# Gate stores spread to one per slot, and six top-16 choices moved to a later stage, in a fused encoder-block kernel

**Profile.** One profiled execution on the slowest core, in us unless ns is written; L12 is line 12 of the kernel. 1 busy time (PEld: TensorE's weight loads), 2 busy tenths in 40 slices (PEclk: granted clock), 3 DMA queues, 4 the chain that ended last, 5 costly groups with the idle time before them and its releaser, 6 DMA issues.

```text
span 3305.9 us, 39137 instructions
## 1 busy us (share of the span) xinstructions
PE 2882.4 (87%) x13536; PEld 2502.0 (76%) x13536; DVE 2238.4 (68%) x2997; ACT 846.8 (26%) x996; POOL 1821.9 (55%) x1093
## 2 busy tenths in 40 slices
PE   7999989999999888787979788888849888998886
PEld 6887878787788878787878787787847677777774
DVE  5017744413504888797978788888859778888889
ACT  1013400101012323232323222332313333433332
POOL 5666645464652756657483838474757453543431
PEclk9999999999999999998999999999979899999998
DMA  5222372232235998888889798989878999999996
GB/s 199 102 91 94 109 258 81 109 133 89 86 105 196 319 319 316 292 315 284 319 268 347 244 350 279 336 289 333 294 278 343 358 361 384 396 372 371 373 378 255
DMA packets 231975, 861.49 MB, mean 261 GB/s; under 512 B 56273, under 2 KB 135249, under 8 KB 138961
## 3 DMA queue, kind: packets, MB, share of 16 engines
q0 software_dynamic: 96256, 402.90, 34.7%
q1 hardware_dynamic: 88944, 400.58, 32.2%
q10 hardware_dynamic: 46688, 57.03, 4.9%
HBM read 809.97 MB, written 50.46 MB: 260 GB/s over the span
## 4 chain that ended last, share of the span: by engine, by line
PE 34%; DVE 15%; issue 15%; POOL 13%; DMA 10%; DVEq 9%; ACTq 2%; ACT 1%; POOLq 1%; SPq 0%
POOL gate_d L619 9%; PE psum L1195 4%; PE psum L1197 4%; PE psum L1196 4%; PE psum L1416 3%; DMA ring<-peer_v 3%; PE psum L1417 3%; PE psum L1418 3%; DVE lo L1013 3%; DVE vg L1024 3%; PE psum L1215 3%; PE psum L1217 3%; PE psum L1216 3%; DMA work<-peer_u,work 2%; DMA work<-products,work 2%
## 5 line engine op out<-in xcount | busy, mean ns | idle before, releaser
L1389 PE MATMUL psum<-src_high,hi 128*128 128x384 f32 x2048 | 734.9, 359 | 215.0 <-DVE lo L1013 208.1
L508 ACT ACTIVATE hi<-ring 128x1024 fp32r<-128x1024 f32 x512 | 533.1, 1057 | 1300.5 <-PE psum L1391 898.3
L1013 DVE TENSOR_TENSOR lo<-ring,hi 128x1024 fp32r<-128x1024 f32 x512 | 620.1, 1222 | 266.9 <-ACT hi L508 235.6
L1391 PE MATMUL psum<-src_high,lo 128*128 128x384 f32 x2048 | 712.0, 348 | 0.0
L1390 PE MATMUL psum<-src_low,hi 128*128 128x384 f32 x2048 | 711.9, 348 | 0.0
L1389 PEld LDWEIGHTS psum<-src_high,hi 128*128 128x128 f32 x2048 | 405.6, 198 | 276.7 <-DVE lo L1013 217.2
L619 POOL DMA_INDIRECT gate_d<-work x256 | 560.7, 2190 | 78.0 <-issue 78.0
L1416 PE MATMUL psum<-hi,ab_high 128*128 128x512 f32 x1024 | 413.1, 403 | 124.0 <-DVE lo L1013 83.9
L592 POOL TENSOR_TENSOR w_low<-ring,w_high 128x1024 fp32r<-128x1024 f32 x160 | 400.2, 2501 | 23.5 <-issue 0.3
L1417 PE MATMUL psum<-lo,ab_high 128*128 128x512 f32 x1024 | 407.3, 398 | 0.0
L1418 PE MATMUL psum<-hi,ab_low 128*128 128x512 f32 x1024 | 406.6, 397 | 0.0
(11 more groups left out here) (201 smaller groups left out, 3858.4 us busy)
## 6 DMA issues: line engine op xcount, KB each, us to landing
ring<-u_units SPq DMA_DIRECT2D x128, 1024.0 KB, 7.1
ring<-peer_v SPq DMA_DIRECT2D x128, 1024.0 KB, 9.5
ring<-w_units SPq DMA_DIRECT2D x79, 1024.0 KB, 4.8
products<-mid ACTq DMA_DIRECT2D x32, 768.0 KB
gate_d<-big ACTq DMA_DIRECT2D x16, 1024.0 KB, 14.3
big<-gate_d SPq DMA_DIRECT2D x24, 512.0 KB, 12.7
big<-products SPq DMA_DIRECT2D x24, 512.0 KB, 14.3
vg<-x_tok ACTq DMA_DIRECT2D x4, 1024.0 KB, 8.2
```

Of the source, the lines that this page charges most:

```text
L508: act.activation(hi4[:, slot % 4, :], wslot[slot // 2][:, half * HALF:(half + 1) * HALF], ACT.Copy).then_inc(hi_done, 1)
L1013: dve.tensor_tensor(lo4[:, slot // 2, half, :], wslot[slot // 2][:, half * HALF:(half + 1) * HALF], hi4[:, slot % 4, :].bitcast(F32), ALU. ...
L1389: pe.matmul(dst, wh, src_high[:, kt, P:SEQ], start=(kt == 0), stop=False)
L1391: mm = pe.matmul(dst, wl, src_high[:, kt, P:SEQ], start=False, stop=(kt == KT - 1))
```

**Starting point.**

| | us |
|---|---|
| median of 3 runs (lowest, highest) | 3308.37 (3302.57, 3309.13) |
| the profiled execution | 3307.74 |
| its span, first to last instruction | 3305.9 |
| first-table stage, head 0 to the first matmul of the second | 1062 to 2461 |
| second-table stage's matmuls | 2461 to 3275 |

**Task.**

```
q  = (x @ w_pq)                       # per head: two halves of 128
s1, s2 = q[0] @ keys1.T, q[1] @ keys2.T          # 128 scores each
v1, i1 = top_k(s1, 16);  v2, i2 = top_k(s2, 16)
cand   = v1[:, None] + v2[None, :]               # 256
vs, ci = top_k(cand, 16)
expert = i1[ci // 16] * 128 + i2[ci % 16]        # of 16384
gates  = softmax(vs)
act    = gelu(peer_u[expert] . x)
y     += sum over the 16 of gates * act * peer_v[expert]    # 8 heads
```

**Patch.**

1. POOL stores one gate column per slot: side 0 in slots 8 to 23, side 1 in slots 24 to 31 and, its second half, in slots 0 to 7 of the next head. The last head first stores the 8 left over from the head before, then its own two per slot as before.
2. The choices of tile 1 for heads 2 to 7 leave q3 of the first stage's heads 1 to 6, and are made in the second stage, in its heads 0 to 5: in slots 1, 3, ... 15 (head 0: slots 10, 13, ... 31). Those of tile 1's heads 0 and 1 stay. Their scores come to a buffer of their own, `late`, in `big`, by a load on SP ahead of each four chunks. DVE's pieces, with their drains, and ACT's exponential are the same code.
3. With three choices per head the loads of scores change order and buffer on SP, and the counts in the waits follow.

```diff
+        late = big[:, 5 * D:6 * D]
+        late_cp = late[:, 0:256]
...
+            def fetch_heads(g, last=False):
+                sp.wait_ge(keys_used, 3 * g + 2)
+                fetch_keys(0, 3 * HEADS + g)
+                load_chunk(4 * g + 1)
+                sp.wait_ge(keys_used, 3 * g + 3)
+                fetch_keys(1, HEADS if last else g + 1)
+                load_chunk(4 * g + 2)
+                load_chunk(4 * g + 3)
+                if not last:
+                    sp.wait_ge(keys_used, 3 * g + 5)
+                    fetch_keys(1, 2 * HEADS + g + 1)
+                    load_chunk(4 * g + 4)
...
+            def four_chunks(r, keys):
+                if keys:
+                    sp.wait_ge(late_used, r)
+                    sp.dma_start(late_cp, keys_g[:, bass.ds(HEADS + 2 + r, 1), :].rearrange("p a n -> p (a n)")
+                                 ).then_inc(late_landed, 16)
...
@@ u_slots and v_slots on ACT
-                    if k % 8 == 7 and not (last and k == 31):
-                        softmax(4 * g + k // 8 + 1)
+                    if k % 8 == 7 and (k < 31 or first):
+                        softmax((1 if first else 3 * g + 2) + k // 8)
...
+                    if choosing and k == (27 if first else 13):
+                        softmax(SOFT_U + h)
...
@@ first_tile on POOL
-                    if k == 16:
+                    if k == (16 if last else 24):
                         pool.wait_ge(staged_s[1], g + 1)
-                        if not isinstance(g, int) or g >= 1:
+                        if not first:
                             pool.wait_ge(scattered[1], 16 * K * g)
-                    if 8 <= k < 24:
+                    if k < 8 and not first:
+                        scatter(1, 8 + k)
+                    if last and 8 <= k < 24:
                         side, j = (k - 8) // 8, 2 * (k % 8)
                         scatter(side, j)
                         scatter(side, j + 1)
+                    elif 8 <= k < 24:
+                        scatter(0, k - 8)
+                    elif k >= 24 and not last:
+                        scatter(1, k - 24)
...
@@ u_slots and v_slots on DVE
-                    elif not last:
-                        choose(4 * g + 4, 0, piece, 1, g)
+                    elif first:
+                        choose(4, 0, 32, piece, 1, 1)
...
+                    if choosing and first and k >= 10 and (k - 10) % 3 == 0:
+                        choose(SOFT_U + h, 0, 16 * (h + 1), (k - 10) // 3, 1, h + 2, True)
+                    if choosing and not first and k < 16 and k % 2:
+                        choose(SOFT_U + h, 0, 16 * (h + 1), k // 2, 1, h + 2, True)
```

More of the change, by code:

```diff
@@ L232, in build @@
         keys_seen = sem("keys_seen")
+        late_landed = sem("late_landed")
+        late_used = sem("late_used")
         zeros_set = sem("zeros_set")
@@ L308, in _, with load_chunk @@
                 sp.wait_ge(key_stored[n], 16 * 8)
-            fetch_keys(0, 0)
+            fetch_keys(1, 0)
+            sp.wait_ge(keys_used, 1)
             fetch_keys(1, 2 * HEADS)
[L313 to L329, removed]
+            def load_chunk(c):
                 for s in range(NW):
                     load_u(c, s)
+            fetch_keys(0, 3 * HEADS)
+            load_chunk(1)
+            sp.wait_ge(keys_used, 2)
+            fetch_keys(1, 1)
+            load_chunk(2)
+            sp.wait_ge(keys_used, 3)
+            fetch_keys(0, HEADS + 1)
+            load_chunk(3)
+            sp.wait_ge(keys_used, 4)
+            fetch_keys(1, 2 * HEADS + 1)
+            load_chunk(4)
+            def fetch_heads(g, last=False):
[10 more added lines that the diff above has]
+                    load_chunk(4 * g + 4)
+            with sp.Fori(1, HEADS - 1) as g:
+                fetch_heads(g)
+            fetch_heads(HEADS - 1, True)
             for s in range(3):
@@ L358, in _ @@
                         load_v(4 * r + q, s)
+            with sp.Fori(1, HEADS - 2) as r:
+                four_chunks(r, True)
+            four_chunks(HEADS - 2, False)
             for c in range(CHUNKS - 4, CHUNKS):
@@ L558, in ln2_sd, with v_slots @@
                 act.activation(sd[:, 0:1], sd[:, 0:1], ACT.Sqrt).then_inc(sd_ready, 1)
-            def v_slots(h, first=False, last=False):
+            def v_slots(h, first=False, last=False, choosing=True):
                 for k in range(24 if last else 32):
@@ L568, in _ @@
             v_slots(0, first=True)
-            with act.Fori(1, HEADS - 1) as h:
+            with act.Fori(1, HEADS - 2) as h:
                 v_slots(h)
-            v_slots(HEADS - 1, last=True)
+            v_slots(HEADS - 2, choosing=False)
+            v_slots(HEADS - 1, last=True, choosing=False)
             for t in range(1, TT):
@@ L627, in first_tile @@
             def first_tile(g, last=False):
+                first = isinstance(g, int) and g == 0
                 for k in range(32):
@@ L630, in first_tile @@
                         pool.wait_ge(staged_s[0], g + 1)
-                        if isinstance(g, int) and g == 0:
+                        if first:
                             pool.wait_ge(zero_done, 16 * 16)
@@ L1164, in _ @@
             v_slots(0, first=True)
-            with dve.Fori(1, HEADS - 1) as h:
+            with dve.Fori(1, HEADS - 2) as h:
                 v_slots(h)
-            v_slots(HEADS - 1, last=True)
+            v_slots(HEADS - 2, choosing=False)
+            v_slots(HEADS - 1, last=True, choosing=False)
             dve.wait_ge(row_used, 3 * K * HEADS)
```

34 lines of the change are left out of this document (20 added, 14 removed).

**Effect.** New time over old: 0.963, so faster.

The changed kernel takes 3188.11 us (median of 4 runs, 3178.28 to 3197.51), against 3308.75 in the 4 runs of the kernel before beside it: a ratio of 0.963 (95% interval 0.9609 to 0.9651). The profiled execution has a span of 3186.3 us, 119.6 less than before.

The account below looks back on a forecast made before the run. POOL's issue was taken to bound slots 8 to 31 of a first-table head, DVE slots 0 to 7. First-table stage -137 us and second-table stage +39 gave -98 against 3307.7: 3210 us, range 3190 to 3230, widened to 3160 to 3260.

Parts of the forecast that it names:

- rival E: First-table heads: DMA gives way, heads reach 151.3 us, second stage pays only +14; -157, 3151 us; chance 0.08.
- The bound now: First-table heads before the change: slots 8 to 31 bound by POOL's issue, slots 0 to 7 by DVE.
- The scatters: First-table slots, one scatter each: POOL needs 4.18 us a slot, below DVE's 4.75, so gathers are issued when buffers are free.
- signs for "right": Profile: single scatters with waits, late quarters near 39 us, few gather waits, DMA above 0.95, second-stage heads 103 to 111.
- sign for "wrong": Changed profile: POOL still solid, DMA at 1.0 with heads of 164 and more, or a new DVE wait for stores.
- rival C: First-table scatters each take 3.70 us beside a busy DVE, POOL needs 182 us a head; +66, 3374 us; chance 0.05.
- The new head, by DMA: First-table loop head: 156.4 us of packet times can hardly shrink; 157 us a head taken, saving 124 over six.
- A: First-table heads: DMA binds harder than its packet times, 163.6 us a head; -52, 3256 us; chance 0.17.
- D: First-table heads: DMA gives only 360 GB/s, 170 us a head; -7, 3301 us; chance 0.03.
- The new head, by engines: First-table loop head: quarters of 38.0, 38.0, 38.6 and 33.4 us plus a 3.3 us gap, sum 151.3.
- The last head: Last first-table head: stores stay two per slot, so its 164.3 us tail to the next stage is costed as unchanged.
- The choices in the second-table stage: Second-table stage: six moved choices cost +7 us in each of heads 1 to 5, +4 in head 0; +39 us.

Follow-up runs that it names:

- the spreading alone: The kernel before with only the gate stores issued one per slot, all choices left in the first-table stage: 3156.88 us, ratio 0.9535.

**Why the prediction was right, and where its steps missed.**

**The sum.** 3210 was forecast and 3188 came, inside the range and 2 us under the forecast's own 3190 to 3230. It is a mixture: loop heads nearer to rival E's 151.3 us than to the forecast's 157, the second stage as forecast, and a last head that was not foreseen, in the other direction. That the sum came so near to 3190 is partly luck: the loop heads missed by 22 us, and the last head gave 8 of them back.

**The bound now.** "Slots 8 to 31 of a head are bound by POOL's issue" holds for the third quarter but only in part for the fourth. Moving the choice alone, with POOL's pattern untouched, gave 9.4 us a head: in the fourth quarter of the kernel before, DVE works off what POOL held up, and its work counts in full. POOL was busy for 20.8 of 52 us there, which I had in the row and read past.

**The scatters.** A slot was to cost POOL 4.18 us with waits between. With the spreading alone it does: scatters of 2.29 us, gathers of 1.39 and 2 x 0.30 make 4.28, and POOL waits for DVE. In the change it costs 4.79 (153.2 / 32), with no wait: scatters take 2.33 us over the whole run against 2.19, within my bounds, but the gathers, which I carried over at 1.39 us, take 1.82. I took a duration for a property of the instruction; it belongs to what runs beside it. Before, 78 of 138 gathers in the same stretch began beside short operations or none and took 0.99 us, which made the low mean; in the change 35 of 163 did. Of my signs for "right", DMA above 0.95 and the second stage's heads came, but not the scatters with waits between them, and DVE's waits for gathers did not go. The text's sign for "wrong", a solid POOL, came true without rival C's price of 3.70 us for every scatter: the mechanism named there is real, the size is in between.

**The new head, by DMA.** The step that failed. 157 us rested on packet times that "can hardly shrink". They shrank to 140 for the same bytes as soon as other limits went. So "relieving POOL meets DMA next" is wrong. With the spreading alone it meets DVE: 145.7 us of work in heads of 155.2, and no wait for a gathered row. With the choice moved as well it meets POOL again, at 4.79 us a slot, and DVE right behind. The term came to -146.4 instead of -124. A and D have the same fault in a stronger form.

**The new head, by engines.** 151.3 us was near what was measured, partly by accident. The quarters were summed as 38.0, 38.0, 38.6 and 36.7 (33.4 and the gap at the loop's end); they take 40.9, 38.9, 38.9 and 34.4. The fourth fell even below its sum. The first grew, since POOL enters it late and DVE waits there for rows once more. The engines themselves can do better than the sum: 146.6 us with half the scatters.

**The last head** was costed at nothing and took 8.4 us more. I had seen the 8 scatters left over from the head before, and gave them room in slots 0 to 7 "where POOL has time". POOL has none in the change: it enters the head solid, and its two scatters per slot begin from that lag. With the spreading alone, where POOL does have time, this head takes 166.1 us, 1.8 more than before.

**The choices in the second-table stage.** +35 forecast for heads 1 to 5, +34.0 measured, and the whole stage +37.9 for +39. The parts: 5 x 8.45 us of DVE's work, 11.3 us more of waiting for the gathered products (48.4 against 37.1 over five heads), and some 20 us of idle time filled. The longer wait was in no term of mine; it is 44.4 with the spreading alone and 46.5 with the move alone, so the choice is not its only cause, and the rest stays open. I had put the choice itself at 11.1 us a head, which is the time its pieces took in the slots of the earlier trace rows with the pauses between them, and the hiding at 3.9, which is about what it was. Two errors of 2 to 3 us a head, too much work and no longer wait, cancelled: that part of the hit is luck.

**The move as such.** I costed one choice at 11.1 us in the fourth quarter against 7 in the second stage, a gain of 4 a head. My own sums spoke against it: a head that keeps four choices takes 156 us by the figure that I used for head 0, below the 157 that I forecast by DMA with three, so by them the move could gain nothing. With the spreading in place it is a gain of 1.3 against a loss of 7, and the change is 31 us slower than its first half alone. The gain is small because, from spreading alone to the change, the fourth quarter gets 5.1 us shorter (39.5 to 34.4) but the first 2.6 longer (38.3 to 40.9), as POOL falls behind; by these marks of slot 0 the gain is 2.1 a head. Two edits that relieve the same quarter can't be summed.

**What to carry to other kernels.**

When an engine's queue is solid, ask whether its durations are its own: sort one instruction's times by what the other engines do at its start before carrying a mean to a new schedule. A high share of DMA time isn't a bound until a run with the same bytes and less of something else refuses to go faster. And test each part of a combined change alone, first in the sums and then in runs: here the first part did all the work, and with the second the kernel is slower than without it.

**What the runs showed of the hardware.**

- A store or gather issued by POOL takes 1.62 or 0.98 us beside a DVE that runs short operations or none, and 2.85 or 2.44 on average beside an operation of 2.3 us. All 102 such stores in five heads of the change end 1.46 to 1.48 us after the end of that one operation, and all but one of the gathers beside it or beside a low half 0.85 to 0.86. Cutting the DVE instructions in two, for the same work, lowers POOL's busy time by 34 us a head.
- The DMA share of the windows passes 1 (1.05 over 133 us), and 0.98 at 350 GB/s was no limit: the same head moves at 410 GB/s.
